# Feed-forward part cut into three groups of hidden chunks instead of two

### Which function is being tuned?

```
def swiglu(h, w_gate, w_up, w_down):
    return (jax.nn.silu(h @ w_gate) * (h @ w_up)) @ w_down
...
        h = modulate(rmsnorm(x, norm_ffn[l]), mod[3], mod[4])
...
            h = jnp.concatenate([hc, h], axis=1)
        if l % 2 == 0:
            y = swiglu(h, ffn_w_gate[l // 2], ffn_w_up[l // 2], ffn_w_down[l // 2])
...
        x = x + mod[5] * y
```

### Which lines change?

One line of the kernel changes. The groups are chunks 0 to 3, 4 to 7 and 8 to 10, where they were 0 to 5 and 6 to 10.

```
-FF_GROUPS = [(0, 6), (6, 11)]
+FF_GROUPS = [(0, 4), (4, 8), (8, 11)]
```

### What did one profiled run look like?

One profiled execution on the slowest core, in us unless ns is written; L12 is line 12 of the kernel. 1 busy time (PEld: TensorE's weight loads), 2 busy tenths in 40 slices (PEclk: granted clock), 3 DMA queues, 4 the chain that ended last, 5 costly groups with the idle time before them and its releaser, 6 DMA issues.

```text
span 1942.3 us, 26171 instructions
## 1 busy us (share of the span) xinstructions
PE 1847.8 (95%) x9334; PEld 1489.9 (77%) x9334; DVE 1241.2 (64%) x1459; ACT 1023.4 (53%) x1190; POOL 98.8 (5%) x149
## 2 busy tenths in 40 slices
PE   5999989899999999989989899999999999999996
PEld 3888855687888888887846778788878888888885
DVE  2654455544333332653565588888989898989897
ACT  3633345534222222552345377777777777777774
POOL 0254000000000000023100000000000000000000
PEclk9999999999999999998999789999999999999998
DMA  8321139323323223232237479999999999999996
GB/s 306 125 66 57 44 128 309 128 66 99 97 87 109 66 93 102 87 101 65 79 129 224 147 259 369 336 359 333 365 328 363 333 369 325 371 327 361 334 360 232
DMA packets 213132, 409.77 MB, mean 211 GB/s; under 512 B 13761, under 2 KB 62017, under 8 KB 213057
## 3 DMA queue, kind: packets, MB, share of 16 engines
q1 hardware_dynamic: 213056, 408.75, 60.2%
HBM read 407.65 MB, written 1.05 MB: 210 GB/s over the span
## 4 chain that ended last, share of the span: by engine, by line
PE 84%; DVE 5%; issue 5%; ACT 3%; DMA 2%; POOL 1%; SPq 0%; ACTq 0%; DVEq 0%; PEldq 0%
PE acc L760 34%; PE acc L836 18%; PE acc L1073 9%; PE acc L863 3%; PE acc L896 2%; PE tmp L885 2%; PE tmp L1021 2%; DMA raw<-w_mod 2%; PE acc L1190 2%; PE acc L951 1%; PE acc L973 1%; PE acc L885 1%; PE tmp L754 1%; ACT w_hi L412 1%; DVE w_lo L415 1%
## 5 line engine op out<-in xcount | busy, mean ns | idle before, releaser
L1885 DVE TENSOR_TENSOR w_lo<-e_raw,w_hi 128x2048 fp32r<-128x2048 f32 (+1 forms) x288 | 603.5, 2112 | 99.4 <-ACT w_hi L1415 97.5
L1415 ACT ACTIVATE w_hi<-e_raw 128x2048 fp32r<-128x2048 f32 (+1 forms) x288 | 507.6, 1773 | 155.3 <-PE acc L760 155.2
L760 PE MATMUL acc<-w_hi,hg_hi 128*128 128x512 f32 x704 | 280.6, 399 | 3.8 <-DVE w_lo L1885 2.9
L760 PE MATMUL acc<-w_hi,hg_lo 128*128 128x512 f32 x704 | 275.7, 392 | 0.0
L760 PE MATMUL acc<-w_lo,hg_hi 128*128 128x512 f32 x704 | 275.3, 391 | 0.0
L415 DVE TENSOR_TENSOR w_lo<-raw,w_hi 128x2048 fp32r<-128x2048 f32 (+2 forms) x68 | 152.8, 2263 | 133.9 <-ACT w_hi L412 133.8
L412 ACT ACTIVATE w_hi<-raw 128x2048 fp32r<-128x2048 f32 (+2 forms) x68 | 125.5, 1868 | 81.8 <-PE acc L836 62.5
L760 PEld LDWEIGHTS acc<-w_hi,hg_hi 128*128 128x128 f32 x704 | 132.8, 189 | 33.6 <-DVE w_lo L1885 6.5
L760 PEld LDWEIGHTS acc<-w_hi,hg_lo 128*128 128x128 f32 x704 | 132.7, 188 | 28.4
L760 PEld LDWEIGHTS acc<-w_lo,hg_hi 128*128 128x128 f32 x704 | 132.9, 189 | 26.0
L836 PE MATMUL acc<-w_hi,hT_hi 128*128 128x512 f32 x368 | 145.3, 395 | 5.2 <-DVE hT_lo L2338 5.2
(11 more groups left out here) (345 smaller groups left out, 3012.8 us busy)
## 6 DMA issues: line engine op xcount, KB each, us to landing
e_raw<-moe_w_gate SPq DMA_DIRECT2D x183, 512.0 KB, 5.4
e_raw<-moe_w_up SPq DMA_DIRECT2D x180, 512.0 KB, 5.1
e_raw<-moe_w_down SPq DMA_DIRECT2D x176, 512.0 KB, 6.1
raw<-w_mod SPq DMA_DIRECT2D x96, 512.0 KB, 5.0
raw<-w_in SPq DMA_DIRECT2D x44, 512.0 KB, 4.7
raw<-ffn_w_gate SPq DMA_DIRECT2D x22, 512.0 KB, 4.1
raw<-ffn_w_up SPq DMA_DIRECT2D x22, 512.0 KB, 5.1
raw<-ffn_w_down SPq DMA_DIRECT2D x20, 512.0 KB, 5.0
```

The source lines that it names most:

```text
L760: mm = nc.tensor.matmul(bank[:, :], st[:, k0 + kk, :], e_moving(wt, q, kk, n0), start=(first and kk == 0 and wt is w_hi and st is st_hi), ...
L1415: ins = nc.scalar.activation(hi, src, ACT.Copy)
L1885: ins = tt(lo, src, hi.bitcast(F32), ALU.subtract)
```

### How fast was the old version?

| What | Value |
|---|---|
| median of 3 runs | 1942.82 us |
| the profiled execution's own time | 1944.4 us |
| its span | 1942.3 us |
| TensorE (PE) busy | 1847.8 us, 95% |
| VectorE (DVE) busy | 1241.2 us, 64% |
| ScalarE (ACT) busy | 1023.4 us, 53% |
| PE, DVE and ACT busy in 575 to 620 us | 45.00, 16.23 and 8.91 us |
| granted clock of TensorE in 442 to 812 us | 1.00 |
| dense feed-forward part | about 446 to 812 us of the span |

### Faster or slower?

The edit cost 0.52% of the run time.

The changed kernel takes 1953.77 us (median of 6 runs, 1952.98 to 1956.69) against 1943.55 us for the kernel before in the same comparison (6 runs, 1941.99 to 1948.39). The ratio is 1.0052, with a 95% interval from 1.0038 to 1.0065. That is 10.1 us slower (1943.55 x 0.0052), inside the range of the prediction and 1.8 us above its figure.

What follows compares the result with a forecast made beforehand. TensorE was taken to bound the stretch, so lost cover behind its waits counts: 4.3 us (aT_lo) + 0.3 (hand-over) + 4.6 (layer 1 start, 4.1 and 0.5) = 9.2 us, giving 1952.0 us, range 1947.5 to 1955.5.

Steps and rivals of the forecast that it cites:

- last hand-over between the halves: Between the two halves: VectorE's two splits and first addition follow the late aT_lo beside a two-block slab; 0.3 us more.
- The wait for aT_lo: Last chunk of each group: TensorE transposes and waits at once, 1.45 us in each of three groups, 4.3 us.
- The start of layer 1: Behind the context transposes: 2.7 us of products instead of 8.19, chain 0.9 us shorter; TensorE starts 4.1 us late.
- The second gates slab: Layer 1's gates: its w_lo hangs on the same VectorE queue, as does the latent norm; 0.5 us more.
- strongest rival: Gates split and norm done before TensorE asks, aT_lo waits pass inside the matmul queue: about 1944 us; within 0.2% given 0.07.

### Why was the prediction right, and where two of its terms were wrong?

**The cause.** The change makes the kernel slower because TensorE has too little work of its own in two places: behind the transposes of each group's last chunk, and behind the transposes of the context tiles at the start of layer 1. From the first feed-forward products to the end of layer 1's gates the changed kernel takes 10.9 us more. In it, the three waits for the last chunk's aT_lo (the low part of its transposed result) take 4.7 us, and about 0.8 us follow in slower matmuls (an estimate: three times the 0.27 us that one such wait cost where only the wait was added). The wait before layer 1's gates takes 4.1 us, and the slow clock behind it 1.6 us. These make 11.2 us; 0.2 us less at the last hand-over between the halves and 0.3 us less in the gates products further on bring it to about 10.7 us.

**The wait for aT_lo.** The prediction said that two slabs to a half put the transposes of a group's last chunk and the wait for their low part back to back, for 1.45 us in each of three groups, 4.3 us in all. The waits came where it put them, three of 1.57 us, 4.7 us in all. What lies on each path is a little more than it said: one copy on ScalarE (0.60 us), both subtractions on VectorE (1.30 us, since the second block's queues behind the first's) and 0.10 us of signals, less the 0.43 us in which TensorE transposes the second block. Two runs show it as the cause. With the transposes put in the middle of the first down slab and nothing else altered, the three waits were gone and the ratio to the kernel before fell from 1.0052 to 1.0026. With two groups kept and only the wait put one slab early, the ratio rose to 1.0020. So the term of 4.3 us was low twice: by 0.4 us of wait, for the second subtraction, and by about 0.8 us of slower matmuls behind the waits, which it left out. It measured about 5.5 us.

**The start of layer 1.** The prediction said that the last group's slabs of four and two blocks leave 2.7 us of products behind the context transposes where 8.19 us stood, so that TensorE waits 4.1 us for the first gates slab's low part. The trace shows 4.12 us. ScalarE's copy of that slab did move ahead, as forecast, and from the first of the context transposes to the end of this low part it now takes 8.5 us (812.38 to 820.92 us) instead of 9.5 us (802.22 to 811.70 us), where the prediction had 0.9 us less. With groups of 4, 3 and 4 chunks, which put 5.4 us there, the wait was 1.4 us, and the ratio was 1.0031.

**What it had missed there: the clock.** The prediction priced only the wait. The 48 gates matmuls behind it took 7.34 us instead of 5.75 us, because the clock was low when they began: the first ones took 0.42 us, later ones 0.28 us, at a start-to-start pitch of 0.21 and 0.12 us. The granted clock over them was 0.79 of full speed, against 1.00 where there was no wait. It had stayed at 1.00 for most of the wait, until 820.5 us, was 0.50 from 821.0 to 823.9 us, while the slow matmuls ran, and 1.00 again from 824.0 us. These are the two levels, 1.2 and 2.4 GHz. The Trainium skill, "TensorE: Matmul & The Clock Gate", section "What's actually happening", names just these two speeds for the array and gives the low one as the default and as what comes back after idling. The trace agrees with that behind the wait of 4.12 us; behind the waits of 1.4 and 1.57 us the granted clock stayed at 1.00.

**The second gates slab.** The prediction added 0.5 us for its low part. That step failed for the changed kernel. TensorE, held up by the slow first gates products, asked for it at 830.07 us, after it was done at 828.8 us, and did not wait. The race exists all the same: with groups of 4, 3 and 4 chunks, where the gates run at the full clock, about 0.4 us of it showed, with the transposes moved and without.

**The last hand-over between the halves.** The prediction added 0.3 us, since VectorE's splits and first addition follow a late aT_lo. That step failed too: this wait fell from 0.4 to 0.2 us. TensorE itself reached it later, by the longer wait and the slower matmuls in front of it, and VectorE was nearly done.

**The sum.** 9.2 us were forecast and 10.1 us measured (10.9 us from the first feed-forward products to the end of the gates, in the profiled executions). Of the two terms that failed, 0.5 and 0.3 us came out as nothing or less; the 0.8 us of slower matmuls and the 1.6 us of slow clock that no term held more than made up for them, with 0.4 us more in the waits for aT_lo. So part of the closeness is luck: errors of both signs stood in the sum.

**The way it could have gone otherwise.** The prediction named as its strongest rival that the matmuls already queued would cover the waits, at about 1944 us. The waits in the trace, 4.7 and 4.1 us of an idle TensorE, rule it out. That a third group costs by its extra additions is ruled out as well: with three groups kept and both places given more work to cover the waits, the kernel took 1944.62 us beside 1944.55 us by the medians, and by the ratio of 1.0009 (1.0000 to 1.0018) it is about 1.8 us slower. A wait of 1.4 us with some 0.4 us behind it accounts for that. The 16 more VectorE instructions, 11.3 us of busy time, cost nothing that could be seen.

### What carries over to other kernels?

Where a pipeline cuts work into groups, look at what each group's last piece has to cover: when a group got shorter here, the number of matmuls, weight slabs and splits stayed the same, but the work between a producer's start and its consumer's wait fell from a whole slab to nothing, and from 8.2 to 2.7 us. Such a wait can be priced from the rows of before, by the chain on the other engines less the work that is left beside it; what the clock does behind it has to be added (next section). Half a slab of work behind the producer (5.4 us) was enough here: moving the transposes forward by two tiles took out three waits, and the matmuls around them ran without a break (312 in 70.74 us, the pace of the kernel before).

### What did the runs show that was not expected?

- The low clock came after the wait of 4.1 us and not after those of 1.4 us. What it cost differed between two kernels with the same wait of 4.1 us: 48 matmuls took 7.34 us in one (granted clock 0.79 over them) and 8.63 us in the other (0.65), against 5.75 us at full clock. The clock fell close to the end of the wait in both; behind it TensorE ran at the low level until 823.9 us in the one, 2.9 us after it came back, and until about 823.0 us in the other, 6.0 us after. A wait of 4.1 us thus cost itself and 1.6 or 2.9 us more here, in one profiled execution each. The second part can't be told from the length of the wait alone.
- A wait of 1.57 us has a tail too, though the granted clock stays at 1.00: the products behind it took 0.27 us longer (87.34 against 87.07 us for the same 384 matmuls).
- One delay of a kernel can hide another. The slow gates products hid the wait for the second gates slab in the changed kernel, and it came out, with about 0.4 us, once the first wait was short.
